# Both mixers' maps applied to token-major X before the value weights

**Profile.** How to read it: one execution, slowest core, us unless ns; L and a number is a source line. 1 busy time by engine, 2 the same in 40 slices (tenths; PEclk the granted TensorE clock), 3 DMA queues, 4 the chain that set the end, 5 groups by cost and what they waited for, 6 DMA issues and landing times.

```text
span 1395.7 us, 16596 instructions; the slowest of 8 cores (1386.1 to 1395.7 us)
## 1 busy us (share of the span) xinstructions
PE 1210.6 (87%) x6090; PEld 958.1 (69%) x6090; DVE 1059.4 (76%) x1463; ACT 673.8 (48%) x805; POOL 67.4 (5%) x69
## 2 busy tenths in 40 slices
PE   3776999999999999999999998977589777868875
PEld 1232788888888888888888877854456555646553
DVE  4788597785866957758669557598899887878876
ACT  2767443342333423323334234255578676666663
POOL 0322300000000000000000001300100000000000
PEclk9989999999999999999999999999699988898887
DMA  9999557665756666656566551479599999999991
GB/s 278 289 337 338 164 171 222 198 191 177 217 185 197 190 195 191 194 176 213 185 199 185 176 169 61 166 232 344 177 332 330 329 336 336 333 330 331 340 330 77
DMA packets 89056, 328.64 MB, mean 235 GB/s; under 512 B 10160, under 2 KB 10560, under 8 KB 84880
## 3 DMA queue, kind: packets, MB, share of 16 engines
q1 hardware_dynamic: 67536, 252.03, 55.8%
q10 hardware_dynamic: 21024, 73.93, 16.8%
q0 software_dynamic: 416, 1.61, 0.4%
HBM read 327.01 MB, written 0.52 MB: 235 GB/s over the span
## 4 chain that ended last, share of the span: by engine, by line
PE 42%; DVE 21%; DMA 21%; issue 7%; ACT 4%; DVEq 2%; POOL 0%; SPq 0%; ACTq 0%; POOLq 0%
PE acc L582 32%; DMA rawb<-wstream 15%; DVE wlo L1137 10%; ACT whi L860 3%; DMA raw<-wstream 3%; DMA xst<-xc 3%; DVE g L1316 2%; PE qb L599 2%; PE acc L766 2%; DVE adab L1471 1%; PE tb L644 1%; PE sc L652 1%; PE tb L544 1%; PE sc L827 1%; PE sc L618 1%
## 5 line engine op out<-in xcount | busy, mean ns | idle before, releaser
L1137 DVE TENSOR_TENSOR wlo<-rawb,whi 128x1024 fp32r<-128x1024 f32 x254 | 301.7, 1221 | 64.9 <-ACT whi L860 62.2
L582 PE MATMUL acc<-xhi,whi 128*128 128x512 f32 (+1 forms) x1152 | 318.3, 348 | 0.7 <-DVE wlo L1137 0.7
L582 PE MATMUL acc<-xhi,wlo 128*128 128x512 f32 (+1 forms) x1152 | 314.1, 344 | 0.0
L582 PE MATMUL acc<-xlo,whi 128*128 128x512 f32 (+1 forms) x1152 | 313.3, 344 | 0.0
L1137 DVE TENSOR_TENSOR wlo<-raw,whi 128x1024 fp32r<-128x1024 f32 (+1 forms) x172 | 192.2, 1131 | 157.7 <-ACT whi L860 157.0
L860 ACT ACTIVATE whi<-rawb 128x1024 fp32r<-128x1024 f32 x254 | 259.0, 1053 | 68.9 <-DMA rawb<-wstream 54.3
L860 ACT ACTIVATE whi<-raw 128x1024 fp32r<-128x1024 f32 (+1 forms) x172 | 166.3, 982 | 251.8 <-PE acc L582 190.7
L582 PEld LDWEIGHTS acc<-xhi,whi 128*128 128x128 f32 x1152 | 184.6, 189 | 24.7 <-ACT whi L860 1.0
L582 PEld LDWEIGHTS acc<-xhi,wlo 128*128 128x128 f32 x1152 | 181.5, 189 | 27.2
L582 PEld LDWEIGHTS acc<-xlo,whi 128*128 128x128 f32 x1152 | 181.5, 189 | 26.4
L1471 DVE CUSTOM_DVE_ANT_0 adab<-adab,silrow 128x1024 f32<-128x1024 f32 x128 | 155.5, 1219 | 9.4 <-DMA adab<-wada_late 8.9
(11 more groups left out here) (239 smaller groups left out, 1265.0 us busy)
## 6 DMA issues: line engine op xcount, KB each, us to landing
rawb<-wstream SPq DMA_DIRECT2D x254, 512.0 KB, 18.2
adab<-wada_late ACTq DMA_DIRECT2D x128, 512.0 KB, 4.2
raw<-wstream SPq DMA_DIRECT2D x113, 512.0 KB, 5.4
adar<-wada_early SPq DMA_DIRECT2D x32, 1024.0 KB, 9.6
raw<-wsmall SPq DMA_DIRECT2D x59, 384.0 KB, 5.0
xst<-xc ACTq DMA_DIRECT2D x16, 384.0 KB, 9.7
adar<-wsmall SPq DMA_DIRECT2D x5, 384.0 KB, 9.2
adar<-wstream SPq DMA_DIRECT2D x1, 512.0 KB, 6.8
```

Source lines behind the costliest of these rows:

```text
L582: ins = pe.matmul(bank[:, lo:hi], w[split_of(n)[0]][:, kk * P:(kk + 1) * P], x[:, CK * j + kk, lo:hi], start=j == 0 and kk == 0 and i == 0 ...
L1137: tt(wlo[slot][:, 0:w], raw_of(n)[0][:, 0:w], whi[slot].bitcast(f32)[:, 0:w], ALU.subtract).then_inc(S["lo_ready"], 1)
```

**Starting point.**

| what | value |
|---|---|
| time, median of 3 runs | 1395.33 us (1395.07 to 1410.39) |
| the profiled execution: time / span of its slowest core | 1397.49 us / 1395.7 us |
| cores, span | 1386.1 to 1395.7 us |
| TensorE busy | 1210.6 us, 87% of the span |
| VectorE busy | 1059.4 us, 76% |
| ScalarE busy | 673.8 us, 48% |
| DMA, whole span | 328.64 MB, mean 235 GB/s |

**Task.**

```python
qd, kd, vd, qh, zf, zb, ih, gh = split_projection(modulate(h, sh1, sc1) @ w_in[l])   # and so for the context
a = softmax(q1 @ k1.T * scale) - lam * softmax(q2 @ k2.T * scale)      # per head
o_da = rms_norm(a @ vd, w) * (1 - lam_init)
o_f  = intra @ ih + (q * exp(b)) @ S                                   # scan over chunks of 64, both directions
o_hg = rms_norm(o_f + flip(o_b), w) * silu(gh)
h = layer_norm(ALPHA * h + gt1 * (concatenate([o_da, o_hg]) @ w_out), ln1_g, ln1_b)
u = modulate(h, sh2, sc2)
out = layer_norm(ALPHA * h + gt2 * (square(relu(u @ w_ff1)) @ w_ff2), ln2_g, ln2_b)
```

**Patch.** The value stripes of both mixers are gone. Since (A X) W equals A (X W), each head's maps from 768 tokens to 64 own tokens are kept (`daf` for attention, `hgf` for the recurrence, the levels written into it as well), for all heads side by side. After the heads comes a stage of 32 steps, 16 feature tiles for each mixer: a tile of token-major X (a "slab", loaded anew, modulated and split) is multiplied by the eight heads' maps, the result is split, and it is multiplied by the value weights of that tile, in natural layout. Slots are 12 to a head instead of 20. The reciprocals of the gates are replaced by Ln and Exp on ScalarE, with one table preloaded. The levels, the norms and the last head's gates move into the new stage. `w2` holds high and low part in one tile, in 5 places later instead of 6; 26 raw buffers instead of 17 serve the output projection and the feed-forward, most of them in the space of X.

```diff
-ZF, ZB, I, K, V = range(5)
-STRIPES = 5
+ZF, ZB, K = range(3)
+STRIPES = 3
 ...
-AFTER = (0, 1, 2, 3, 4, 6, 7, 8)
+AFTER = (0, 0, 1, 1, 2, 3, 3, 4)
 ...
+ADA_FIRST = {6: 1, 7: 1, 8: 1, 10: 1, 11: 1}
+ADA_HEAD = {0: 1, 1: 1, 2: 1, 3: 1, 4: 2, 5: 2, 6: 2, 7: 1, 8: 1, 9: 1, 10: 1, 11: 1}
+ADA_LAST = {0: 1, 1: 1, 2: 1, 3: 1, 4: 2, 5: 1, 7: 1, 8: 1}
+ADA_STEPS = {m: 1 + m % 2 for m in range(KT, 2 * KT)}
 ...
+            def gathered(m):
+                i, maps = m % KT, ((dah, dam) if m < KT else (hgh, hgm))
+                bank = sc[:, m % 2 * BANK:(m % 2 + 1) * BANK]
 ...
+                for p, (x, a) in enumerate(((0, 0), (1, 0), (0, 1))):
 ...
+                    for t in range(NT_TILES):
 ...
+                        ins = pe.matmul(bank, slab(i)[:, x, t * P:(t + 1) * P], maps[a][:, t, :], start=p == 0 and t == 0, stop=p == 2 and t == NT_TILES - 1)
+                ins.then_inc(S["y_full"], 1)
+            def valued(m):
 ...
+                for h in range(HEADS):
+                    ins = pe.matmul(acc_all[:, 2 * HV * h:2 * HV * (h + 1)], y2[m % 2][:, h, :, :], w2[slot_of(n)][:, :, HV * h:HV * (h + 1)],
+                                    start=i == 0 and h % 2 == 0, stop=i == KT - 1, skip_group_check=True)
 ...
+            for m in range(VALUES):
+                if m == INTER_STEP + 1:
+                    inter_weights(HEADS - 1)
+                if LEVEL_STEP < m <= LEVEL_STEP + LEVELS + 1:
+                    level(m - LEVEL_STEP)
 ...
+                gathered(m)
+                if m > 0:
+                    valued(m - 1)
 ...
+            def gate_chain(h, d):
+                z, s, lg = chain(h, d)
 ...
+                act.activation(z[:, cols], z[:, cols], ACT.Exp)
+                act.drain()
+                act.activation(s[:, cols], z[:, cols], ACT.Ln, bias=1.0)
+                act.drain()
+                act.activation(s[:, cols], s[:, cols], ACT.Exp, scale=-1.0).then_inc(S["gsig_ready"], 1)
+                act.drain()
+                act.activation(lg[:, cols], s[:, cols], ACT.Ln, scale=lbc[:, 2 + d:3 + d], bias=lbc[:, d:d + 1]).then_inc(S["glf_ready"], 1)
 ...
-                ts(g2[:, cols], g1[:, cols], 1.0, None, ALU.add)
-                dve.drain()
-                dve.reciprocal(g2[:, cols], g2[:, cols]).then_inc(S["gsig_ready"], 1)
 ...
+            def slab_modulate(m):
+                dve.wait_ge(slab_loaded[m % SLABS], 16 * (m // SLABS + 1))
+                dve.wait_ge(S[f"mrow_loaded{m % 2}"], 16 * (m // 2 + 1))
+                x = slab_raw(m).rearrange("p (t f) -> p t f", f=P)
+                parts = ((slice(0, CTX_TILES), 2, CTX_TILES), (slice(CTX_TILES, NT_TILES), 0, NT_TILES - CTX_TILES))
+                for t, r, n in parts:
+                    tt(x[:, t, :], x[:, t, :], mrow[m % 2][:, r + 1:r + 2, :].to_broadcast([P, n, P]), ALU.mult)
+                dve.drain()
+                for t, r, n in parts:
+                    ins = tt(x[:, t, :], x[:, t, :], mrow[m % 2][:, r:r + 1, :].to_broadcast([P, n, P]), ALU.add)
+                ins.then_inc(S["slab_mod"], 1)
+            def slab_low(m):
+                dve.wait_ge(S["slab_hi"], m + 1)
+                tt(slab(m)[:, 1, :], slab_raw(m), slab(m).bitcast(f32)[:, 0, :], ALU.subtract).then_inc(S["slab_lo"], 1)
+            def gathered_low(m):
+                dve.wait_ge(S["y_hi"], m + 1)
+                tt(y2[m % 2][:, :, 1, :], blocks_of(sc[:, m % 2 * BANK:(m % 2 + 1) * BANK]), y2[m % 2].bitcast(f32)[:, :, 0, :],
+                   ALU.subtract).then_inc(S["y_lo"], 1)
```

More of the change, by code:

```diff
@@ L61 @@
 BIG_CHUNKS = HEADS * BIG
-LAST = [("stripe", c) for c in (0, 1, 2, 3, 4, 5, 6, 8, 7, 9)]
-OUT_ORDER = [*range(HEADS - 1), *range(HEADS, KT), HEADS - 1]
+EVENTS = 2 * BIG
+LAST_ORDER = (K, ZF, ZB)
+LAST = [("stripe", 2 * k + j) for k in LAST_ORDER for j in range(2)]
 def _order():
@@ L152, in sb @@
         return t
+    rows = nc.dram_tensor("rows", [KT, 4, P], f32, kind="Internal").ap()
     ident = sb("ident", [P, P])
@@ L221, in build @@
     arow = [sb(f"arow{v}", [4, 512]) for v in range(2)]
-    adar = [sb(f"adar{i}", [P, 4, 512]) for i in range(4)]
-    assert cur[0] <= own_place, (cur[0], own_place)
+    adar = {i: sb(f"adar{i}", [P, 4, 512]) for i in (0, 1, 3, 2)}
+    assert cur[0] <= da_place + 5 * HO * 4, (cur[0], da_place)
+    assert tiny_place + 4096 <= cur[0] - 4 * 512 * 4, (tiny_place, cur[0])
     cur[0] = diag_place
     diag = sb("diag", [P, D])
-    cur[0] = work
+    mrows = daf[0:32, NT_TILES - 1, 0:2 * P].rearrange("p (v f) -> p v f", v=2)
+    cur[0] = start_place
+    mrow = [sb(f"mrow{b}", [P, 4, P]) for b in range(2)]
+    assert cur[0] <= chain_place
+    cur[0] = chain_place
     gex = sb("gex", [P, 2, HO])
@@ L267, in build @@
-    hacc = sb("hacc", [P, KT, OWN])
+    assert cur[0] <= chain_end, (cur[0], chain_end)
+    cur[0] = chain_place
+    xlf = [nc.alloc_sbuf_tensor_at(f"xlf{i}", [P, 2, NT], f32, offset=cur[0] + i * slab_bytes) for i in range(2)]
+    xlate = [sb(f"xlate{i}", [P, 2, NT], f32r) for i in range(2)]
+    assert cur[0] <= chain_end, (cur[0], chain_end)
+    cur[0] = own_place
+    hgh = sb("hgh", [P, NT_TILES, HO], f32r)
+    assert cur[0] <= own_end, (cur[0], own_end)
+    dah = nc.alloc_sbuf_tensor_at("dah", [P, NT_TILES, HO], f32r, offset=x_place)
@@ new lines, in build @@
+    y2 = [w2[RING_A - 1][:, b, :].rearrange("p (h v n) -> p h v n", h=HEADS, v=2) for b in range(2)]
+    cur[0] = x_place
+    mix = sb("mix", [P, KT, 2, OWN], f32r)
+    gate = sb("gate", [P, HO])
+    ors = sb("ors", [P, HO])
+    assert cur[0] <= x_place + 2 * slab_bytes
+    cur[0] = da_place
+    ybuf = sb("ybuf", [P, D])
+    hv_place = cur[0]
+    hv = sb("hv", [P, HO])
+    osq = sb("osq", [P, HO])
+    cur[0] = hv_place
+    fhl = [sb(f"fhl{b}", [P, 4, 2, OWN], f32r) for b in range(2)]
@@ L273, in build, with rawb_after, slab, slab_raw @@
     ff = sb("ff", [P, 4, OWN])
-    fhl = [sb(f"fhl{b}", [P, 4, 2, OWN], f32r) for b in range(2)]
-    assert cur[0] <= work, (cur[0], work)
+    assert cur[0] <= da_place, (cur[0], da_place)
+    xo = nc.alloc_sbuf_tensor_at("xo", [P, KT, OWN], f32, offset=diag_place + 4 * (D // 2))
     cur[0] = start_place
[L277 to L281, removed]
+    w2 += [sb(f"w2_{i}", [P, 2, CW], f32r) for i in range(RING_A, RING_B)]
+    assert cur[0] <= chain_end
+    cur[0] = x_place + 4 * slab_bytes
+    IN_SLABS = 12 * slab_bytes // (4 * CW)
+    rawb = [sb(f"rawb{i}", [P, CW]) for i in range(IN_SLABS)]
+    cur[0] = x_place + 2 * slab_bytes
+    IN_LATE = 2 * slab_bytes // (4 * CW)
+    rawb += [sb(f"rawb{i}", [P, CW]) for i in range(IN_SLABS, IN_SLABS + IN_LATE)]
+    rawb += raw
+    cur[0] = work
+    IN_ADA = 3
+    rawb += [sb(f"rawb{i}", [P, CW]) for i in range(len(rawb), len(rawb) + IN_ADA)]
+    RAW_B = len(rawb)
+    def rawb_after(i):
+        if i < IN_SLABS:
+            return (4 * CW * (i + 1) - 1) // slab_bytes + 1
+        return 14
+    def slab(m):
+        if m < 12:
+            return xk[:, m + 4, :, :]
+        return xk[:, m - 10, :, :] if m < 14 else xlate[m - 14][:, :, :]
+    def slab_raw(m):
+        if m < 12:
+            return xkf[:, m + 4, 1, :]
+        return xkf[:, m - 10, 1, :] if m < 14 else xlf[m - 14][:, 1, :]
     def ps(name, cols):
@@ L309, in build, with whi, wlo @@
     rawb_loaded = [nc.alloc_semaphore(f"rawb_loaded{i}") for i in range(RAW_B)]
+    slab_loaded = [nc.alloc_semaphore(f"slab_loaded{m}") for m in range(SLABS)]
     main_free = [S["main_free0"], S["main_free1"]]
+    def whi(slot):
+        return w2[slot][:, 0, :]
+    def wlo(slot):
+        return w2[slot][:, 1, :]
     def raw_of(n):
@@ L392, in bank_of, with t_inter, t_mix, chain @@
     def bank_of(h, k):
-        s = STRIPES * h + k
+        s = STRIPES * h + (LAST_ORDER.index(k) if h == HEADS - 1 else k)
         return acc[s % 2], main_free[s % 2], s // 2 + 1
-    T_INTER, T_I0, T_I1, T_MIX, T_V0, T_V1 = range(6)
-    def t_use(h, n):
-        return 6 * h + n
+    def t_inter(h):
+        return 2 * HEADS - 1 if h == HEADS - 1 else 2 * h
+    def t_mix(h):
+        return 2 * HEADS - 2 if h == HEADS - 1 else 2 * h + 1
+    def chain(h, d):
+        if (h, d) == (HEADS - 1, 1):
+            x = xkf
+            return x[:, 2, 0, :], x[:, 2, 1, :], x[:, 3, 0, :]
+        return g1[:, :], g2[:, :], lf[:, :]
     def own(buf, h):
@@ L453, in _ @@
                 sp.dma_start(adar[t % 4][:, :, :], wada_early[t]).then_inc(S[f"ada0_loaded{t % 4}"], 16)
-            for n in range(EARLY, N_CHUNKS):
+            for n in range(EARLY, A_CHUNKS):
                 if n < EARLY + IN_PLACE:
@@ new lines, in rows_load @@
+            def rows_load(m):
+                if m == 0:
+                    sp.wait_ge(S["qk_ready"], HEADS)
+                    sp.wait_ge(S["rows_stored"], 64)
+                if m > 1:
+                    sp.wait_ge(S["slab_mod"], m - 1)
```

(215 more changed lines are left out.)

763 lines of the change are left out of this document (329 added, 434 removed).

**Outcome.** Run time went up by 5.9%.

| | before | after |
|---|---|---|
| time, median | 1402.86 us (1395.07 to 1410.62, 4 runs) | 1484.14 us (1480.18 to 1499.78, 4 runs) |
| ratio, 95% interval | | 1.059 [1.0512, 1.0668] |
| profiled execution: time / span of its slowest core | 1397.49 / 1395.7 us | 1480.18 / 1478.4 us |
| TensorE / VectorE busy in the span | 1210.6 / 1059.4 us | 1197.7 / 1055.2 us |
| data moved | 328.64 MB | 338.83 MB |

The kernel became 5.9% slower; forecast was 1270 us. TensorE's busy time hardly fell, though by the forecast the change takes 304 us of its work out of the heads and adds about 166 (32 steps of 5.2 us) in the new stage.

A forecast was written before the change was run, and what follows sets the result against it. It took TensorE to bound the rewritten stretch, with VectorE and the loads near behind. From 1395 us it took 304 for the heads, added 205 for the new stage and took off 16 and 10: 1270 us, range 1212 to 1325.

The forecast's parts named there:

- Two of five stripes a head: Heads: eight half chunks of 24 matmuls at 4.24 us removed, 34 us a head; with transposes and products 38, 304 in all.
- 16 us less: Rest after the new stage: about ten more chunks already loaded when it starts, each 1.6 us, so 16 us saved.
- I take 55 us: Heads: one head falls from 93 us to 55 us once the change takes out 38 us.
- VectorE's 50 us: Heads: VectorE's work a head, 67 us before, keeps about 50 us after losing splits, sums and reciprocals.
- the 257 GB/s of loads: Heads: 14 MB of loads a head in 55 us need 257 GB/s.
- the way to the other side: Heads stay at 75 us (two raw buffers, gate chain), first 16 value steps 10 us each: 1470 us; slower given 0.02.
- together about 205 us: New value stage: 32 serial steps, 5.2 us each, 7 in the first 16 where VectorE has more work; 205 us added.
- the 10 us forecast for the last head's longer slots: Last head: its longer slots give another 10 us less.

**Why the prediction was wrong.**

The time forecast was 1270 us, the time measured 1484.14 us: 5.9% above the kernel before, where 9% below was forecast.

What the change removes was sized rightly. Two of five stripes a head are 34 us of TensorE, and chunks that run without a break still take 8.48 us, twice the 4.24 us of a half chunk. That the last stage runs at the rate of its loads held too: 476 us against 485, where 16 us less was forecast.

The step that failed is "I take 55 us" for a head. It took TensorE's remaining work for the head's length, because VectorE's 50 us and the 257 GB/s of loads seemed to fit beside it when each was taken alone. A head took 75 us, the eight together 600 us where 756 had been, so 156 us came back and not 304. The 75 us had even been named, with their cause in part (two raw buffers), as the way to the other side, at a chance of 0.02 for slower. With neither sums nor weight loads in the heads, a head still took 61 us, of which TensorE was busy 57 (298 of 320 us), so TensorE's own share was nearly right.

The main cause of the slowdown: while TensorE was full (439 of 440 us at a clock of 1.00), it hid two streams of loads with two buffers each, the weights and the modulation sums. Both pass through VectorE in one fixed order, and each buffer's next load starts only when VectorE has done with it. With a shorter head these two streams, not TensorE, set the pace: TensorE was busy 358 of 440 us on the same core, and the DMA engines moved less per second than before (182 against 193 GB/s). The loads themselves were no slower (in the median a weight load of 512 KB took 4.5 us from issue to landing, and 4.6 us before; a load for a sum 4.2 and 4.3 us); they were issued too late, since SyncE waited 417 of 440 us for VectorE to free a raw buffer. A weight load went out every 5.6 us, where a head of 55 us needs one every 3.9 us. That the streams are the cause is shown by taking out one at a time: without the sums the stripes took 523 us and the kernel 1396.16 us; without the heads' weight loads 527 us and 1406.69 us; without both, and with the queries turned later, 489 us and 1345.51 us. In the kernel before, taking the sums out changed nothing (1392.29 and 1398.14 us beside 1394.22). It is not who issues the loads: with the sums' loads given to GpSimd, the kernel took 1499.49 us. About half of what the sums cost in the heads is VectorE's time, and the rest their loads: with the sums kept and only their loads gone, the two cores whose clock was not held down took 562 and 569 us for the stripes, between some 602 with both and some 524 with neither. That the number of buffers sets the pace is argued from these waits; more raw buffers were not tried.

The falling clock took its part. Here are four stretches of core 0 in the heads of the changed kernel: a full one, one after idle time, and one of each again.

```profile
410.00:418.00 8.00, 8.00 (x48) 7.11 (x47) 6.28 (x11) 1.58 (x2) 0.00 (x0) 1.00 0.71 224
426.00:432.00 6.00, 6.00 (x26) 5.14 (x26) 2.01 (x6) 1.06 (x1) 0.00 (x0) 0.69 0.74 247
432.00:440.00 8.00, 8.00 (x48) 7.03 (x47) 5.64 (x13) 3.49 (x5) 0.00 (x0) 1.00 0.44 128
461.00:468.00 7.00, 6.04 (x20) 4.92 (x20) 3.65 (x7) 0.85 (x1) 0.00 (x0) 0.55 0.61 187
```

After idle times of 4.8 and 5.5 us TensorE works for a while at the lower of its two levels, 1.2 GHz instead of 2.4, and 20 matmuls are recorded in 7 us where 48 took 8 us at the upper level. The Trainium skill, "TensorE: Matmul & The Clock Gate", HAM oscillation, describes this: waits for data between bursts of matmuls throttle the engine, which begins the next burst cold; by that, the rows agree. The mean clock of 0.89 over the heads is 22% of the time at half speed: an estimate of at most 48 us of 440, or 8 us a head (0.22 x 440 / 2, over 5.8 heads). But the clock mostly follows from the waits (with both streams gone it was 0.98) and hardly sets the pace: cores 4 and 5 had 0.77 from 240 to 600 us and took 608 and 606 us for the stripes, the other cores with about 0.90 took 600 to 606. Over the whole span, too, cores 4 to 7 ended with the others:

```profile
die 0 (median of its cores): 1474.5 us, clock 0.891
die 1 (median of its cores): 1475.3 us, clock 0.838
```

The second step that missed is the value stage, "together about 205 us", measured 252. TensorE's part was nearly right: with the sums gone, the second sixteen steps took 88 us, 5.5 us a step where 5.2 was forecast. In the first sixteen a load of modulation rows (4.3 us) came in each step, behind VectorE's modulation of the slab and before the next, and made a step 8.7 us instead of 7; the sum had counted VectorE's work and no load. With fourteen of these loads left out a step took 7.6 us and the kernel 1462.02 us. In the second half the DMA engines were the limit (0.89 busy, 111 us instead of 83), since the loads of 24 sums and 21 early weight chunks had been put there; with only the sums' loads left out it took 89 us. The forecast also has a slip here: sixteen steps of 7 us and sixteen of 5.2 are 195 us, not 205, so the stage missed its own terms by 57 us.

The misses are 148 us in the heads, 47 us in the value stage, and 17 us elsewhere, where 26 us less were forecast and 9 came: 212 of the 214 us between forecast and result. These parts are of core 0; the 10 us forecast for the last head's longer slots rested on no row.

**What to carry to other kernels.**

When work is taken from the engine that is full, the new length of the stage is not the next engine's busy time. Follow each buffer's ring (load, first user, second user, next load) through the in-order engines that it shares with other rings. The links alone are not enough. Here the landing of a weight load (about 4.3 us, between the medians of 4.5 and 4.1 of its two sizes), the split on ScalarE (0.94) and that on VectorE (1.08) are 6.3 us. For 14 loads through two buffers that is an estimate of 44 us a head. But two loads, one round of both buffers, took 11.1 us; the other 4.8 us were waits, behind the neighbours' work and for TensorE. So read in the old kernel whether the load issues already follow on the freeing of a buffer (here 409 of 440 us of SyncE's time), and compare how often a load is issued with how often the shorter stage needs one. That leaving a stream out of the old kernel changes nothing, as here, says only that the full engine hides it, not how much room it has. And what is added as a serial stage is paid in full, while what is removed is paid back only down to the next limit.

**What was not expected of the hardware.**

A lower clock can be nearly free. In the profiled run of the changed kernel, core 4 shows a clock of 0.81 in stretches where TensorE is full, neither of the two levels, and core 0 shows 1.00:

```profile
302.00:304.00 2.00, 2.00 (x10) 1.65 (x9) 1.93 (x5) 0.00 (x0) 0.00 (x0) 0.81 0.00 0
304.00:306.00 2.00, 2.00 (x9) 1.69 (x8) 1.58 (x4) 0.99 (x2) 0.00 (x0) 0.81 0.63 119
```

A chunk's 48 matmuls took 9.78 us on core 4 and 8.48 on core 0, yet both ended the stripes within 9 us of each other, in 608 and 600 us: there was idle time to take up the longer matmuls. Where TensorE was nearer to the limit, in the kernel without the sums, two cores with a clock of 0.88 instead of 0.91 ended some 20 us late. The Trainium skill, "TensorE: Matmul & The Clock Gate", Seeing it yourself, tells of a current limit that holds a whole die at 13 of 16 clock pulses (0.81) under dense matmuls on several of its cores. The value agrees. The rest does not agree in these two traces: the kernel before, denser, shows the 0.81 on none of its cores, and 1.00 nearly throughout its heads; cores 0 to 3 after the change never show it; and it held two cores at a time, 4 and 5 up to 667 us, 6 and 7 only from 964 us on. What sets it off stays open. It isn't always free either: in another execution of the kernel before, cores 4 to 7 had mean clocks of 0.78 to 0.79 and took 1490 to 1493 us, and cores 0 to 3 took 1387 to 1393.
